# Loading each unit of weights as two transfers of half a unit

**Trace summary.** How to read it: one execution, slowest core, us unless ns; L and a number is a source line. 1 busy time by engine, 2 the same in 40 slices (tenths; PEclk the granted TensorE clock), 3 DMA queues, 4 the chain that set the end, 5 groups by cost and what they waited for, 6 DMA issues and landing times. The chain is left out here.

```text
span 761.4 us, 7574 instructions; the slowest of 8 cores (756.2 to 761.4 us)
## 1 busy us (share of the span) xinstructions
PE 688.3 (90%) x2826; PEld 416.7 (55%) x2826; DVE 631.6 (83%) x670; ACT 566.2 (74%) x649; POOL 18.9 (2%) x27
## 2 busy tenths in 40 slices
PE   1999999999999998999999999898989797978796
PEld 1665654534545554555666565565555454554464
DVE  2777889689879988888897979879797978887887
ACT  2867999775888777977786776867676777776885
POOL 0000000000000000400000000000000000000011
PEclk9999999999999999888888888999999999999899
DMA  8999999999999999999999999999999999999992
GB/s 257 341 336 345 339 344 339 344 343 345 337 340 343 343 344 343 342 346 333 325 334 343 337 346 343 341 343 343 344 339 343 343 347 345 343 343 337 341 339 76
DMA packets 19620, 253.13 MB, mean 332 GB/s; under 512 B 2264, under 2 KB 2264, under 8 KB 3328
## 3 DMA queue, kind: packets, MB, share of 16 engines
q1 hardware_dynamic: 19104, 251.67, 96.6%
q10 hardware_dynamic: 304, 0.60, 0.3%
q0 software_dynamic: 176, 0.38, 0.2%
HBM read 252.12 MB, written 0.52 MB: 332 GB/s over the span
## 5 line engine op out<-in xcount | busy, mean ns | idle before, releaser
L1121 DVE TENSOR_TENSOR low<-raw,hi 128x2048 fp32r<-128x2048 f32 (+1 forms) x230 | 512.9, 2258 | 97.3 <-ACT hi L807 96.1
L807 ACT ACTIVATE hi<-raw 128x2048 fp32r<-128x2048 f32 (+1 forms) x230 | 425.7, 1885 | 75.7 <-DMA raw<-w_up 30.5
L477 PE MATMUL ps<-hi,x_hi 128*66 128x512 f32 x348 | 145.5, 418 | 0.1
L479 PE MATMUL ps<-hi,x_lo 128*66 128x512 f32 x348 | 144.7, 416 | 0.0
L477 PE MATMUL ps<-low,x_hi 128*66 128x512 f32 x348 | 100.3, 413 | 2.6 <-DVE low L1121 2.5
L477 PE MATMUL ps<-hi,xg_hi 128*66 128x512 f32 (+1 forms) x224 | 90.3, 403 | 4.7 <-ACT hi L807 4.4
L479 PE MATMUL ps<-hi,xg_lo 128*66 128x512 f32 (+1 forms) x224 | 89.1, 398 | 0.0
L647 PE MATMUL ps<-low,f_st 128*128 128x512 f32 x176 | 55.1, 439 | 25.7 <-DVE low L1121 25.4
L477 PEld LDWEIGHTS ps<-low,x_hi 128*66 128x66 f32 x348 | 49.8, 145 | 40.0 <-DVE low L1121 6.6
L477 PEld LDWEIGHTS ps<-hi,x_hi 128*66 128x66 f32 x348 | 51.3, 147 | 35.1 <-issue 1.8
L479 PEld LDWEIGHTS ps<-hi,x_lo 128*66 128x66 f32 x348 | 51.2, 147 | 34.2 <-issue 1.4
(11 more groups left out here) (167 smaller groups left out, 520.4 us busy)
## 6 DMA issues: line engine op xcount, KB each, us to landing
raw<-w_up SPq DMA_DIRECT2D x44, 2048.0 KB, 18.7
raw<-w_in SPq DMA_DIRECT2D x28, 2048.0 KB, 22.2
raw<-w_down SPq DMA_DIRECT2D x22, 2048.0 KB, 20.2
raw<-w_o SPq DMA_DIRECT2D x8, 2048.0 KB, 18.2
raw<-w_ple_gate SPq DMA_DIRECT2D x14, 1024.0 KB, 17.7
raw<-w_b_out SPq DMA_DIRECT2D x4, 2048.0 KB, 18.6
raw<-w_a_out SPq DMA_DIRECT2D x4, 2048.0 KB, 18.4
raw<-w_ple_gate SPq DMA_DIRECT2D x1, 2048.0 KB, 18.2
```

Source lines behind the costliest of these rows:

```text
L477: mm = pe.matmul(o, x_hi[:, first + k, 0:rows], cols, start=is_hi and first + k == 0, stop=not is_hi and first + k == chunks - 1)
L479: pe.matmul(o, x_lo[:, first + k, 0:rows], cols, start=False, stop=False)
L807: f(hi[:, q % HI_SLOTS, a:b], raw[:, u % RAW_SLOTS, h * HALF + a:h * HALF + b], ACT.Copy).then_inc(hi_ready, 1)
L1121: dve.tensor_tensor(low[:, u % RAW_SLOTS, part], raw[:, u % RAW_SLOTS, part], as_f32(hi[:, q % HI_SLOTS, a:b]), ALU.subtract).then_inc(lo_ ...
```

**Starting point.**

| | before |
|---|---|
| time, median of 3 runs | 764.08 us |
| the profiled execution's own time | 763.16 us |
| its span, slowest core | 761.4 us |
| spans of the 8 cores | 756.2 to 761.4 us |
| PE busy | 688.3 us (90%) |
| VectorE busy | 631.6 us (83%) |
| ScalarE busy | 566.2 us (74%) |
| queue of the weights | 251.67 MB, 19,104 packets, 96.6% of the span of 16 DMA engines |
| rate over the span | 332 GB/s |

**Reference program.**

```python
h = rmsnorm(x, mix_pre_g)
a_in, b_in, gates = split(h @ w_in)                  # w_in: 2048 x 7168
a = a_val * sigmoid(a_gate)                          # then a causal conv of 31 taps, LayerNorm, silu
y_a = a @ w_a_out                                    # 1024 x 2048
pooled = causal_pool_minus_self(b_in)                # windows 2, 4, 8, 16, then pool_w per group
y_b = (mixed * pool_scale) @ w_b_out                 # 1024 x 2048
g_a, g_b = split(sigmoid(gates))
x = x + rmsnorm((g_a * y_a + g_b * y_b) @ w_o, mix_post_g)
up = causal_conv3(rmsnorm(x, ffn_pre_g) @ w_up)      # w_up: 2048 x 11264
x = x + rmsnorm((gelu(u_gate) * u_val) @ w_down, ffn_post_g)   # w_down: 5632 x 2048
e = (p @ w_ple) * sigmoid(x @ w_ple_gate)            # 256 x 2048 and 2048 x 2048
x = x + rmsnorm(e, ple_post_g)
```

**Patch.** Each unit gets two semaphores, one for each half. SyncE issues a unit as two transfers of 128 rows of 8 KB (`pool_w` and the first load of `w_ple`: two transfers of a half of what they had), and waits before each for PE to have used that half of the unit before in the slot. ScalarE, and PE in the units that aren't split, wait for the half that they read. The pieces of `w_ple_gate` keep their size and semaphores, but each waits for its half of the slot as well. The last piece of `w_ple` is as before.

```diff
-        raw_in = [sem(f"raw_in{s}") for s in range(RAW_SLOTS)]
+        raw_in = [[sem(f"raw_in{s}_{h}") for h in range(2)] for s in range(RAW_SLOTS)]
...
             for u, (name, *at) in enumerate(UNITS):
 
-                if u >= RAW_SLOTS:
-                    sp.wait_ge(halves_used, used(u - RAW_SLOTS))
                 s, src = u % RAW_SLOTS, w[name]
-                if name == "pool_w":
-                    sp.dma_start(raw[:, s, 0:HALF], src).then_inc(raw_in[s], 16)
-                    continue
                 for i in at:
                     src = src[i]
-                if u in PIECES:
+                if u == U_PLE_END:
+                    sp.wait_ge(halves_used, used(u - RAW_SLOTS))
                     for i, part in enumerate(PIECES[u]):
                         part = slice(*part)
                         sp.dma_start(raw[:, s, part], src[:, part]).then_inc(piece_in[u][i], 16)
                     continue
-                part = slice(0, PLE_LATE if u == U_PLE else UNIT)
-                sp.dma_start(raw[:, s, part], src[:, part]).then_inc(raw_in[s], 16)
+                half = {"pool_w": HALF // 2, "w_ple": PLE_BLOCK}.get(name, HALF)
+                for h in range(2):
+                    if u >= RAW_SLOTS:
+                        sp.wait_ge(halves_used, used(u - RAW_SLOTS, 1 if u - RAW_SLOTS in (U_POOL, U_PLE) else h))
+                    part = slice(h * half, (h + 1) * half)
+                    sp.dma_start(raw[:, s, part], src[:, part]).then_inc(piece_in[u][h] if u in PIECES else raw_in[s][h], 16)
...
             def plain_block(u, bank, x_st):
 
-                pe.wait_ge(raw_in[u % RAW_SLOTS], 16 * (u // RAW_SLOTS + 1))
                 for k in range(HC):
+                    if k % 4 == 0:
+                        pe.wait_ge(raw_in[u % RAW_SLOTS][k // 4], 16 * (u // RAW_SLOTS + 1))
...
                 if u in PIECES:
                     act.wait_ge(piece_in[u][h], 16)
-                elif (u, h - 1) not in SPLIT_NO:
-                    act.wait_ge(raw_in[u % RAW_SLOTS], 16 * (u // RAW_SLOTS + 1))
+                else:
+                    act.wait_ge(raw_in[u % RAW_SLOTS][h], 16 * (u // RAW_SLOTS + 1))
```

More of the change, by code:

```diff
@@ L543, in _ @@
                     turn_u(1)
-            pe.wait_ge(raw_in[U_POOL % RAW_SLOTS], 16 * (U_POOL // RAW_SLOTS + 1))
+            for h in range(2):
+                pe.wait_ge(raw_in[U_POOL % RAW_SLOTS][h], 16 * (U_POOL // RAW_SLOTS + 1))
             pool_w = raw[:, U_POOL % RAW_SLOTS, 0:HALF].rearrange("p (c d) -> p c d", d=PGD)
@@ L690, in _ @@
             pe.wait_ge(p_in, 16)
-            pe.wait_ge(raw_in[u % RAW_SLOTS], 16 * (u // RAW_SLOTS + 1))
+            pe.wait_ge(raw_in[u % RAW_SLOTS][0], 16 * (u // RAW_SLOTS + 1))
+            pe.wait_ge(raw_in[u % RAW_SLOTS][1], 16 * (u // RAW_SLOTS + 1))
             pe.wait_ge(pt_paired, 3)
@@ L722, in _ @@
                             pe.wait_ge(filled, 3)
-                            pe.wait_ge(raw_in[U_GATE % RAW_SLOTS], 16 * (U_GATE // RAW_SLOTS + 1))
+                            pe.wait_ge(raw_in[U_GATE % RAW_SLOTS][0], 16 * (U_GATE // RAW_SLOTS + 1))
                             pe.wait_ge(x3_f_ready, 1)
```

**After the run.** Change in run time: +0.54%.

The changed kernel takes 768.14 us (median of six runs, 767.38 to 769.77), the kernel before 764.46 us beside it: a ratio of 1.0054, with an interval of 1.0039 to 1.0069. It is slower, by 4.1 us at that ratio: little, but clear of the interval. The forecast was 763.5 us.

A forecast was written before the change was run, and what follows sets the result against it. The prediction took the stream of weights, at 343 GB/s with DMA engines always busy, to bound the kernel. It summed 764.1 - 1.5 + 1 = 763.6 us and forecast 763.5 us, with 8 chances in 10 for 756 to 771 us.

The forecast's parts named there:

- What bounds the kernel: Whole span: the weight stream, 251.67 MB at 343 GB/s, takes 734 of 761.4 us; earlier starts do not shorten it.
- What rows of 8 KB cost: Weight transfers with rows of half the length: about 7 us if all came from the shape; 1 us counted.
- one bad slice: The dip to 328 GB/s between 710 and 740 us, standing in one slice alone; 1 us of it was counted.
- The 30 us: From 710 to 740 us, with w_ple_gate on the wire: 343, 328 and 348 GB/s, a mean of 339.7.
- What the earlier issue gives back: First half-slot loads issued about 3 us earlier: about 1.5 us back where the rate sags, and a little at the head.
- The sag: In the 40 us from 340 us on, the rate is 330 GB/s against 343, worth 1.5 us.
- The sum: Whole kernel: 764.1 us, less 1.5 us for the earlier first half, plus 1 us for shorter rows, gives 763.6 us.

**Why the prediction was wrong.**

**What bounds the kernel: right, but for a stretch on four cores.** The forecast held that the stream of weights sets the time, and that no engine's earlier start can shorten it. In the kernel before, the DMA engines are busy all the time at 341 to 343 GB/s from 30 to 700 us; after the change they are as busy at 339 or 340, and the time rose by 0.54%, though ScalarE and PE now start on half a unit. The stretch that does not fit comes below, with the earlier issue.

**What rows of 8 KB cost: mis-sized, and this is the step that failed.** The forecast saw a possible price of 7 us: 339.7 GB/s while the weights that already came in rows of 8 KB were on the wire, against 343. It then put that down to one bad slice and counted 1 us. The main cause of the slowdown is the length of the rows. With one transfer for a unit, issued as before, and only the rows cut into two runs of 8 KB (with a gap of 256 bytes between them in DRAM), the kernel took 1.0082 of its time before, 6.2 us more instead of the 1 us counted, and the rate was 340 GB/s on all cores. The changed kernel, whose rows have no gap, ran at 339 or 340. With two transfers for a unit that keep rows of 16 KB it took 0.9984, at 343 or 344 GB/s on all cores. The number of transfers costs nothing.

The 30 us from which the forecast read the 339.7 GB/s were a poor scale all the same: after the change the same 30 us, with transfers of the same shape, have a mean of 342 GB/s. That they pointed the right way was luck; a loss of 1% needs a long stretch or a run of its own to be read.

Per packet the price is small; these are estimates, with the packets spread evenly over the engines. The run with rows cut in two has 33,184 - 19,104 = 14,080 packets more, 880 for each of 16 engines; 6.2 us over 880 is 7 ns each. With the rows cut in four, again with gaps, it is 42,240 packets more, 2,640 for each, and 23.0 us (3.02% of 760.26 us): 8.7 ns each. With the intervals that is 5.6 to 8.5 ns and 8.1 to 9.3 ns, so the two may be the same. It counts because the engines are never idle.

The Trainium skill, "DMA: Bandwidth & Descriptors", section "Why small descriptors are slow (HBM only)", names a fixed overhead of about 3 cycles for each packet, beside one cycle for every 32 bytes. An estimate by that page, with a row as a packet: 16 KB take 512 + 3 cycles, two rows of 8 KB 518, four of 4 KB 524, or 0.6% and 1.7% more. The first lies just under the interval of the run with rows cut in two (0.82%, from 0.65 to 0.98) and inside that of the changed kernel, measured a second time (0.67%, from 0.49 to 0.86). The second is far under what the rows cut in four cost (3.02%, from 2.80 to 3.23), and there the measurement decides. The section "Rules for kernel authors" on "DMA: Bandwidth & Descriptors" of the Trainium skill asks for 128 partitions and 1 MB or more in a transfer. Transfers of 1 MB with rows of 16 KB, over only 64 partitions each, did run at the full rate here (343 or 344 GB/s), and those with rows of 8 KB over 128 did not (339 or 340): neither the size nor the partitions decided. No run here tells whether the price is paid in the DMA engines or in the memory.

**What the earlier issue gives back: 1.5 us forecast, nothing found end to end.** The forecast took a sag to 330 GB/s from 340 us on for a queue that ran short, and meant the earlier issue to fill it. On one chip the changed kernel and the same kernel with both transfers held back until the whole slot was free took 1.0067 of before each (766.75 and 767.15 us), with intervals that could still hide a gain of 1.5 us. The sag was that of four cores, not of the kernel: before the change only the cores on which PE's granted clock had a mean of 0.83 from 300 to 500 us, a mix of its two levels (1.2 and 2.4 GHz), had it. From 340 to 380 us they ran at 323 to 330 GB/s and the other four at 341 to 343; on the profiled core PE had been busy 134.8 of the 140 us up to 340 us. Two of the eight, one of each kind (busy us of the engines, granted clock, DMA share, GB/s):

```profile
core 3: us, PE busy (x) PEld busy (x) DVE busy (x) ACT busy (x) POOL busy (x), PEclk, DMA share, GB/s
300.00:500.00 200.00, 193.25 (x776) 121.35 (x775) 173.04 (x195) 154.18 (x166) 9.40 (x12) 0.83 0.99 340
...
core 6: us, PE busy (x) PEld busy (x) DVE busy (x) ACT busy (x) POOL busy (x), PEclk, DMA share, GB/s
300.00:500.00 200.00, 183.12 (x795) 111.47 (x796) 175.76 (x197) 156.61 (x167) 9.40 (x12) 0.97 1.00 343
```

At the lower clock PE is busy 193 of 200 us, and the four cores ran at 338 to 340 GB/s; the other four at 343. The queue was shorter on the four: for loads of `w_up` issued from 300 to 500 us, the median time from issue to landing was 12.4 to 15.2 us there, and 19.7 to 20.8 us on the others. So slots came free late, and a short queue for the sag, as the forecast had it, fits these rows. After the change the six cores at 0.83 or 0.84 and the two at 0.96 and 0.99 are alike, at 339 or 340:

```profile
core 0: us, PE busy (x) PEld busy (x) DVE busy (x) ACT busy (x) POOL busy (x), PEclk, DMA share, GB/s
300.00:500.00 200.00, 193.44 (x775) 121.74 (x774) 173.07 (x194) 154.75 (x162) 9.39 (x12) 0.83 0.99 340
...
core 2: us, PE busy (x) PEld busy (x) DVE busy (x) ACT busy (x) POOL busy (x), PEclk, DMA share, GB/s
300.00:500.00 200.00, 182.82 (x790) 107.95 (x789) 175.14 (x192) 157.34 (x160) 9.39 (x12) 0.99 1.00 340
```

So the change may help a core whose PE is slowed, against a ceiling that the short rows have lowered. If so, it is not by the earlier issue alone. In the executions on which the two ratios of 1.0067 rest, the cores whose granted clock had a mean of 0.950 or less over the whole span took 758.9 us on average before the change, and the others, at 0.963 or more, 756.6; in the changed kernel it is 763.2 and 762.8, and with the late issue 763.1 and 762.7. The 2.3 us by which the slowed cores were behind shrink to 0.4 with the late issue as well (16 slowed cores before, 16 in the changed kernel, 10 with the late issue). Whether the start on half a unit does that, or the short rows only hide it, stays open: the late issue was not profiled on a core at the lower clock, and the early start was not tried apart from the short rows.

**The sum.** With the measured terms it is 764.5 us, plus 0.7 to 0.8% for the rows (5.4 to 6.1 us), less nothing for the issue: 770 us. The kernel took 768.1. The 2 us between are not accounted for; measured a second time, the changed kernel took 1.0067 of before, which on 764.5 us would be 769.6.

**What to carry to other kernels.**

Where the DMA engines are busy all the time, the length of the contiguous row in a transfer is a cost of its own, apart from the size of the transfer: here 0.8% for 8 KB instead of 16 KB, and 3% for 4 KB (the latter measured only with a gap between the rows). Before a transfer is cut so that its consumers can start earlier, ask whether they or the stream set the end, and cut it across the rows, not through them, where the consumers allow it. A term that a short stretch of a trace shows at 1% should be checked on a stretch where it can be read, not cut from 7 us to 1 by taste.

**What was not expected of the hardware.**

Rows of 8 KB are still short enough for their number to count: a packet added by cutting a row of 16 KB cost about 7 ns on each engine (an estimate, as above). A transfer itself was free: 113 more of them, with 16 completions each, ran at 343 or 344 GB/s and in 0.9984 of the time. And the four cores of one execution on which PE's clock was at 0.83 over 200 us streamed 3 to 5 GB/s less there than the other four, with the DMA share still at 0.99 or 1.00 and loads landing 12 to 15 instead of 20 us after their issue: a DMA share near full did not show here how much was queued.
